# The next layer's modulation in halves of the contraction during gate-and-up, with a ring of five weight slots

## What was changed

Layer 1's modulation moves from layer 0's down phase into its gate-and-up phase. Each dot product is cut into two halves of 512 elements, so there are 96 items of two half dot products; the second half adds to the result of the first. Groups 2 to 21 have up to five places for an item on VectorE. The weights come through SyncE's queue, in two slots of half the size. The tiles for the condition rows and these weights lie where two slots of wr were; wr is used as a ring of five, in the down phase too, and in both layers. A high half then waits for the product five before its own. The gains of layer 1's norms are made at step 8 of the down phase instead of its end.

```diff
         s8 = ExitStack()
         sb("s8_at", [P, 2 * KC * P], F32, s8)
         gs_up = sb("gs_up", [P, 8, 2, HALF], F32R, s8)
-        crow_f = sb("crow_f", [P, 2, D_MODEL], F32, s8)
-        wada_f = sb("wada_f", [P, 2, D_MODEL], F32, s8)
-        dots = sb("dots", [P, D_MODEL], mybir.dt.bfloat16, s8)
+        s8.close()
+        s8 = ExitStack()
+        sb("s10_at", [P, 2 * KC * P + 3 * 2 * KH * HALF + 5 * 2 * KH * P], F32, s8)
+        crow_f = sb("crow_f", [P, 2, KH * P], F32, s8)
...
-        SLOT = {i: n for n, i in enumerate(ORDERS[1])}
+        RING = 5
+
+        def w_slot(f, i):
+
+            return order_of(0).index(i) if f == 0 else (nth(f, i) - 8) % RING
+
+        def d_slot(st):
+
+            return (7 * (FC - 1) + st) % RING
+
+        def slot_free(n):
+
+            return n + (1 if n < RING else 8 - RING)
 
...
+        ITEMS = 2 * 48
+
+        def items_at(f, place):
+
+            if 2 <= f <= 11:
+                n = 5 * (f - 2) + place
+                return (n,) if n < ITEMS // 2 else ()
+            n = ITEMS // 2 + 5 * (f - 12) + place - 1
+            return (n,) if f >= 12 and ITEMS // 2 <= n < ITEMS else ()
 
...
+                def load_half(n):
+
+                    h, m = n // 48, n % 48
+                    if n % 48 == 0:
+                        if h:
+                            sp.wait_ge(adao_used.sem, LATE + n)
+                        else:
+                            sp.wait_ge(f_pr.sem, f_pr.at(l, 7))
+                        sp.dma_start(crow_f[:, :, :], crow_d[:, :, h * KH * P:(h + 1) * KH * P]).then_inc(crow_o_in.sem, 16)
+                    elif n >= 2:
+                        sp.wait_ge(adao_used.sem, LATE + n - 1)
+                    sp.dma_start(wada_f[:, n % 2], wada_c[:, m, h * KH * P:(h + 1) * KH * P]).then_inc(next_in[n % 2].sem, 16)
+
                 for f in range(FC):
 
                     if f >= 1 and f + 2 < FC:
                         sp.wait_ge(f_wlo.sem, f_wlo.at(l, low_nth(f, 4)))
                         load_raw(f + 2)
-                    if f:
-                        store(f - 1)
+                    for place in range(5):
+                        if l + 1 < DEPTH:
+                            for n in items_at(f, place):
+                                if n + 2 < ITEMS:
+                                    load_half(n + 2)
+                        if f and place == 0:
+                            store(f - 1)
+                    if f == 1 and l + 1 < DEPTH:
+                        load_half(0)
+                        load_half(1)
 
                 def load_d(st):
 
...
                         ks = slice(k * P, (k + 1) * P)
                         for n, (w, a) in enumerate(((0, 0), (0, 1), (1, 0))):
                             for j in range(2):
-                                mm = MM(ps[:, bank + j, 0:QC], wr[:, SLOT[i], w, ks], t[:, a, k, j * QC:(j + 1) * QC],
+                                mm = MM(ps[:, bank + j, 0:QC], wr[:, w_slot(f, i), w, ks], t[:, a, k, j * QC:(j + 1) * QC],
                                         start=(first and k == 0 and n == 0), stop=(k == KH - 1 and n == 2), skip_group_check=True)
                     mm.then_inc(f_pr.sem, 1)
 
...
                         src = sums_of(f, SUM_OF[i])
                         act.wait_ge(f_s.sem, f_s.at(l, 2 * f + (1 if i in (5, 6) else 2)))
                     if f:
-                        act.wait_ge(f_pr.sem, f_pr.at(l, nth(f - 1, i)))
-                    A(wr[:, SLOT[i], 0, :], src, ACT.Copy).then_inc(f_whi.sem, 1)
+                        act.wait_ge(f_pr.sem, f_pr.at(l, slot_free(nth(f, i) - 8)))
+                    A(wr[:, w_slot(f, i), 0, :], src, ACT.Copy).then_inc(f_whi.sem, 1)
 
                 for n in range(16, 24):
                     if n + 2 < 24:
...
                 def d_high(st):
 
                     act.wait_ge(d_in[st % 4].sem, d_in[st % 4].at(l, d_landed(st)))
-                    if st >= 4:
-                        act.wait_ge(f_pr.sem, f_pr.at(l, 7 * FC + st - 3))
-                    else:
-                        act.wait_ge(f_pr.sem, f_pr.at(l, nth(FC - 1, ORDERS[1][st])))
-                    A(wr[:, st % 4, 0, :], d_raw(st), ACT.Copy).then_inc(f_whi.sem, 1)
+                    act.wait_ge(f_pr.sem, f_pr.at(l, slot_free(7 * (FC - 1) + st)))
+                    A(wr[:, d_slot(st), 0, :], d_raw(st), ACT.Copy).then_inc(f_whi.sem, 1)
 
                 def g_high(n):
 
...
                     if following:
                         weight_high(f + 1, 5)
                     silu1(f)
+                    if l + 1 < DEPTH and f in (1, 11):
+                        act.wait_ge(crow_o_in.sem, 32 if f == 1 else 48)
+                        A(crow_f[:, :, :], crow_f[:, :, :], ACT.Silu).then_inc(crow_o_ok.sem, 1)
                     if following:
                         for i in (2, 7, 3):
                             weight_high(f + 1, i)
 
                 for st in range(STEPS_D):
                     d_high(st)
-                    if st == 8 and l + 1 < DEPTH:
-                        act.wait_ge(crow_o_in.sem, 32)
-                        A(crow_f[:, :, :], crow_f[:, :, :], ACT.Silu).then_inc(crow_o_ok.sem, 1)
...
                     if src is None:
                         src = sums_of(f, SUM_OF[i])
                     dve.wait_ge(f_whi.sem, f_whi.at(l, nth(f, i)))
-                    TT(wr[:, SLOT[i], 1, :], src, wr[:, SLOT[i], 0, :].bitcast(F32), ALU.subtract).then_inc(f_wlo.sem, 1)
+                    TT(wr[:, w_slot(f, i), 1, :], src, wr[:, w_slot(f, i), 0, :].bitcast(F32), ALU.subtract).then_inc(f_wlo.sem, 1)
 
                 dve.wait_ge(x_back.sem, x_back.at(l, 16))
                 def residual(dst, bank0, gate, sem, last):
...
                     TT(g, g, v_sg1, ALU.mult).then_inc(f_ev.sem, 1)
+
+                def next_modulation(n):
+
+                    h, m = n // 48, n % 48
+                    if n == 0:
+                        dve.wait_ge(vec_in.sem, vec_in.at(l + 1, 16))
+                    if m == 0:
+                        dve.wait_ge(crow_o_ok.sem, 2 + h)
+                    dve.wait_ge(next_in[n % 2].sem, 16 * (n // 2 + 1))
+                    for s in range(2):
+                        if s:
+                            own.settle()
+                        else:
+                            dve.wait_ge(adao_used.sem, LATE + n)
+                        at0 = mods[:, l + 1, m, s:s + 1] if h else vecs[:, V_BADA + m:V_BADA + m + 1]
+                        ins = V.tensor_tensor_reduce(z[:, :, KH * P:HALF], wada_f[:, n % 2, :].rearrange("p (c n) -> p c n", c=KC),
+                                                     crow_f[:, s, :].rearrange("p (c n) -> p c n", c=KC), 1.0, at0,
+                                                     ALU.mult, ALU.add, mods[:, l + 1, m, s:s + 1])
+                        if s:
+                            ins.then_inc(adao_used.sem, 1)
+                        else:
+                            own.inc(ins)
+
+                def extra(f, place):
+
+                    if l + 1 < DEPTH:
+                        for n in items_at(f, place):
+                            next_modulation(n)
 
                 scaled(0, 0, 0)
                 scaled(0, 0, 1)
                     if following:
                         weight_low(f + 1, 1)
                         weight_sums(f + 1, 0)
+                    extra(f, 0)
                     middle(f)
+                    extra(f, 1)
                     if following:
                         weight_low(f + 1, 6)
+                    extra(f, 2)
+                    if following:
                         weight_low(f + 1, 5)
+                    extra(f, 3)
+                    if following:
                         weight_low(f + 1, 2)
                         weight_sums(f + 1, 1)
                     upper(f)
                     if following:
                         weight_low(f + 1, 7)
                     gate2(f)
+                    extra(f, 4)
                     if following:
                         weight_low(f + 1, 3)
 
                 def d_low(st):
 
                     dve.wait_ge(f_whi.sem, f_whi.at(l, d_nth(st) - 28))
-                    TT(wr[:, st % 4, 1, :], d_raw(st), wr[:, st % 4, 0, :].bitcast(F32), ALU.subtract).then_inc(f_wlo.sem, 1)
+                    TT(wr[:, d_slot(st), 1, :], d_raw(st), wr[:, d_slot(st), 0, :].bitcast(F32), ALU.subtract).then_inc(f_wlo.sem, 1)
 
                 def g_low(n):
 
...
                                 ins = STT(xo[:, at0 + a0:at0 + a1], ps[:, bank, a0:a1], gate[:, s:s + 1], xo[:, at0 + a0:at0 + a1], ALU.mult, ALU.add)
                             ins.then_inc(f_res.sem, 1)
 
-                def next_modulation(m):
-
-                    if m == 0:
-                        dve.wait_ge(vec_in.sem, vec_in.at(l + 1, 16))
-                        dve.wait_ge(crow_o_ok.sem, 2)
-                    dve.wait_ge(next_in[m % 2].sem, 16 * (m // 2 + 1))
```

(34 more changed lines are left out.)

## What the kernel has to compute

```python
def trunk_layer(x, cond, p, ctx):
    sh1, sc1, g1, sh2, sc2, g2 = jnp.split(jax.nn.silu(cond) @ p['w_ada'] + p['b_ada'], 6, axis=-1)
    h = rmsnorm(x, p['norm1_g']) * (1 + sc1) + sh1
    ...
    x = x + g1 * mix
    h2 = rmsnorm(x, p['norm2_g']) * (1 + sc2) + sh2
    gu = h2 @ p['ffn_w_gu']
    x = x + g2 * ((jax.nn.silu(gu[..., :D_FF]) * gu[..., D_FF:]) @ p['ffn_w_down'])
    return x, (ckv, krope, st_f, st_b)
```

## Where the time went without the edit

| | us |
|---|---|
| Median of three runs | 3414.81 (3406.81 to 3417.32) |
| Profiled execution, its own time | 3412.83 |
| Span of the profile | 3411.0 |
| TensorE matmul busy | 3207.2 (94%) |
| VectorE busy | 1959.9 (57%) |
| ACT busy | 1185.4 (35%) |
| GpSimd busy | 491.7 (14%) |
| One dot product of 1024 (line 2670), 96 of them | 1.284, its read 0.083 |
| Mean granted TensorE clock | 0.957 of full speed |

### Profiler output for the unedited kernel

One profiled execution on the slowest core, in us unless ns is written; L12 is line 12 of the kernel. 1 busy time (PEld: TensorE's weight loads), 2 busy tenths in 40 slices (PEclk: granted clock), 3 DMA queues, 4 the chain that ended last, 5 costly groups with the idle time before them and its releaser, 6 DMA issues.

```text
span 3411.0 us, 49405 instructions
## 1 busy us (share of the span) xinstructions
PE 3207.2 (94%) x20482; PEld 2902.6 (85%) x20482; DVE 1959.9 (57%) x3055; ACT 1185.4 (35%) x1940; POOL 491.7 (14%) x374
## 2 busy tenths in 40 slices
PE   5999999999699999987989999999997999999999
PEld 4998766669599999987979987666696999999999
DVE  5894745547865555489645947455416555554432
ACT  3222445552432232232132224455525322223321
POOL 0010322222011111101000103222220111111000
PEclk7997999999799999999999979899998999999999
DMA  6310000015222222377531100000210222223642
GB/s 262 97 36 1 12 5 5 3 74 189 85 72 77 78 78 78 122 245 258 161 118 47 36 1 13 4 5 3 81 72 33 90 61 76 78 78 127 191 143 98
DMA packets 98670, 280.76 MB, mean 82 GB/s; under 512 B 9424, under 2 KB 12944, under 8 KB 93968
## 3 DMA queue, kind: packets, MB, share of 16 engines
q1 hardware_dynamic: 91536, 252.44, 22.2%
q0 software_dynamic: 6912, 25.17, 2.6%
HBM read 227.60 MB, written 49.98 MB: 81 GB/s over the span
## 4 chain that ended last, share of the span: by engine, by line
PE 77%; DVE 13%; ACT 4%; DMA 4%; issue 2%; POOL 0%; SPq 0%; DVEq 0%; ACTq 0%
PE ps L1391 28%; PE ps L913 11%; PE ps L1422 10%; PE ps L1304 7%; DVE dots L2670 3%; DVE dots_o L2489 2%; PE ps L1269 2%; PE ps L1138 2%; PE ps L1291 2%; PE ps L1290 2%; PE ps L1292 2%; DMA wada_f<-wada_c 2%; PE ps L1080 1%; PE ps L1040 1%; DVE pmx L2379 1%
## 5 line engine op out<-in xcount | busy, mean ns | idle before, releaser
L1391 PE MATMUL ps<-t_low,wr 128*128 128x288 f32 x4224 | 582.4, 300 | 20.7 <-ACT diag L1860 10.8
L1391 PEld LDWEIGHTS ps<-t_low,wr 128*128 128x128 f32 x4224 | 576.6, 192 | 22.0 <-issue 16.6
L1391 PE MATMUL ps<-t_up,wr 128*128 128x288 f32 x3168 | 440.1, 300 | 19.1 <-DVE t_up L2517 10.8
L1391 PEld LDWEIGHTS ps<-t_up,wr 128*128 128x128 f32 x3168 | 432.5, 192 | 24.0 <-issue 14.7
L913 PE MATMUL ps<-a_hi,w_halves 128*128 128x384 f32 x1992 | 411.9, 338 | 13.9 <-DVE a_lo L2034 6.2
L1422 PE MATMUL ps<-gs_low,wr 128*128 128x288 f32 x2688 | 367.6, 298 | 22.3 <-DVE z L2659 10.2
L1422 PEld LDWEIGHTS ps<-gs_low,wr 128*128 128x128 f32 x2688 | 360.9, 190 | 28.2 <-DVE wr L2637 13.9
L913 PEld LDWEIGHTS ps<-a_hi,w_halves 128*128 128x128 f32 x1992 | 349.2, 188 | 24.7 <-DVE a_lo L2034 8.1
L2379 DVE TENSOR_REDUCE pmx<-ps 128x1 f32<-128x384 f32 (+1 forms) x400 | 213.7, 542 | 175.3 <-PE ps L1269 171.4
L1304 PE MATMUL ps<-pt,va 128*128 128x512 f32 (+1 forms) x608 | 302.2, 579 | 0.0
L2465 DVE TENSOR_TENSOR wr<-z,wr 128x512 fp32r<-128x512 f32 x228 | 181.9, 799 | 187.9 <-ACT wr L1809 187.9
(11 more groups left out here) (308 smaller groups left out, 4518.2 us busy)
## 6 DMA issues: line engine op xcount, KB each, us to landing
f_raw<-wdn SPq DMA_DIRECT2D x176, 256.0 KB, 3.7
acts<-z SPq DMA_DIRECT2D x44, 576.0 KB, 7.1
f_raw<-wgu SPq DMA_DIRECT2D x24, 1024.0 KB, 6.0
wada_f<-wada_c POOLq DMA_DIRECT2D x48, 512.0 KB, 3.9
z<-wgu SPq DMA_DIRECT2D x20, 1024.0 KB, 6.4
w_raw<-win SPq DMA_DIRECT2D x32, 512.0 KB, 3.8
gs_low<-acts SPq DMA_DIRECT2D x56, 288.0 KB, 3.4
wada_o<-wada_b SPq DMA_DIRECT2D x24, 512.0 KB, 4.3
```

The source lines that it names most:

```text
L1391: mm = MM(ps[:, bank + j, 0:QC], wr[:, SLOT[i], w, ks], t[:, a, k, j * QC:(j + 1) * QC], start=(first and k == 0 and n == 0), stop=(k == K ...
```

## Timing with the edit

Run time went up by 11.5%.

The changed kernel takes 3801.93 us, median of four runs, against 3414.57 us: a ratio of 1.1147, 95% interval 1.1114 to 1.1179, 387 us slower. The prediction was 3680 us with a range to 3745 us: the right direction, and 122 us too little.

What follows compares the result with a forecast made beforehand. TensorE was taken to set the gate-and-up time, busy 449 of 450 us. Waits of 278 us plus 30 for dot products, less 45 returned in the down phase, gave +263 to +270: 3680 us, range 3625 to 3745.

Steps and rivals of the forecast that it cites:

- The mechanism of the waits: Gate-and-up, both layers: three TensorE releases queue on VectorE behind weight work, 6.8 us a group over 20 groups, 136 to 140 us per layer.
- the upper sum: Gate-and-up: releases a group's last product; stands behind weight 2's low half and two weight sums, idling TensorE 3.7 us per group.
- up1: Gate-and-up: product 6 waits for it; it stands behind weight 3's low half, whose high half waits for product 1; 2.4 us.
- the middle sum: Gate-and-up: stands behind weight 1 and two sums after product 5, so comes about 0.7 us late for product 7.
- the dot products ahead of it: Layer 0's gate-and-up: a dot-product pair delays the middle sum, with reads about 1.6 us, over 19 groups 30 us.
- the prediction's sum: Whole kernel: 278 + 30 - 45, given as +263 to +270 us.
- The return in the down phase: Layer 0's down phase: without dot products it runs at layer 1's pace, returning at most about 47 us, counted as 45.
- the step from waits to time: Whole kernel: TensorE's idle time in gate-and-up, 278 us, was added to the kernel time as it stood.

## Afterwards

### Why the kernel became slower, and where the prediction fell short

**The main cause** is the order of VectorE's program behind a shorter ring. With five slots a weight's high half waits for the product five before its own, two products later than with seven. The low halves and weight sums that need these high halves stood in VectorE's program ahead of three sums that TensorE waits for, and VectorE came to the sums only after them. So TensorE waited for work that it needed behind work that it did not need yet. The ring of five alone, without the moved modulation, took 3796.27 us against 3412.9 us; with the same ring and the moved modulation, but the sums that TensorE waits for ahead of the weight work, the kernel took 3367.48 us. In the changed kernel 278.5 us of such waits and 158.6 us that came with them, less 47.7 us returned in layer 0's down phase, make up the 387 us to within 3 us.

**The mechanism of the waits was right, and their sizes were close.** The prediction named three waits of TensorE in each group: 3.7 us for the upper sum, 2.4 us for up1, 0.7 us for the middle sum. They measured 3.5, 2.27 and 0.42 us in layer 1. In layer 0 the wait for the middle sum grew by 26 us in all, where 30 were forecast for the dot products ahead of it. Forecast for both layers 308 us (278 for the waits and 30 for the dot products), measured 278.5 us. (The upper end of the prediction's sum, +270 us, follows from no term: with 140 us a layer it is +265.)

**The return in the down phase was right.** 45 us were forecast from layer 1's pace; layer 0's down phase fell from 331.1 to 283.4 us, 47.7 us.

**What failed is the step from waits to time.** The sum counted only the idle time, and let every product after a wait take 3.2 us. It had no term for the clock. TensorE's clock fell with the waits: granted 0.87 in layer 0 and 0.90 in layer 1 where it had been 1.00, and after a wait of 2.27 us a product took 4.85 us at a granted clock of 0.50 in its first three us. The two gate-and-up phases grew by 437.1 us, 158.6 us more than these waits. Counted from the start of one matmul to the next, some 140 us of that are slower matmuls; the rest lies mostly at the edges of the waits, about 0.15 us each. With the upper sum alone moved ahead of the weight work, waits of 140 us went and the kernel became 208 us faster; with up1 alone moved ahead, 95 us of waits went and 145 us of time. So a us of wait removed brought about 1.5 us. The Trainium skill, TensorE: Matmul & The Clock Gate, section "HAM oscillation — how this bites in real kernels", says that a kernel which waits for its data between short stretches of matmuls pays the clock's transition again at every stretch. The trace agrees in part: the products behind 35 of the 42 waits for up1 were slow, and those behind the other seven ran at full pace.

**The loss by clock does not add up wait by wait.** A product at 4.85 instead of 3.20 us costs 1.65 us. If each of the 42 waits for up1 cost that, moving up1 ahead would have saved 69 us of clock beside the 95, and it saved 50. The traces, counted from start to start, show why. In the changed kernel 35 of the 42 products behind these waits were slow, by some 1.5 us each, 54 us in all. So were those behind 34 of the 40 waits for the upper sum (70 us) and behind 10 of the 40 for the middle sum (17 us). With up1 moved ahead the 54 us went, and 15 of the 17; but now the products behind all 40 waits for the upper sum were slow, and they lost 89 us. So a wait's price depends on the waits around it. What decides whether the clock falls at a wait is not settled: in one group of layer 0 the matmuls after a 3.47 us wait ran at full pace and those after the next, of 2.27 us, did not.

**The moved dot products** cost 51 us in layer 0's gate-and-up phase, 762.8 against 711.8 us with the ring alone changed, which ate the 48 us of the down phase. That too was order and not work: with the sums ahead of the weight work, and the middle sum ahead of its dot products too, the phase with the same dot products took 519.6 us, against 518.5 us in the kernel before.

### What to carry to other kernels

When a buffer ring gets shorter, ask not only whether data still comes in time, but what stands behind the later wait on each engine that executes in order; work that releases the bottleneck goes ahead of preparations for later. Price a recurring wait of TensorE above its idle time: here a us of wait cost about 1.5 us. And look at the phase without the moved work: layer 1 got no moved dot product and still lost 192.8 us, which pointed to the ring.

### What the runs showed that was not expected

Waits of 2.27 us, once a group of some 28 us, were enough to keep bringing TensorE's clock down: with the upper sum moved ahead, only these and the short waits for the middle sum were left in layer 1, and the products behind 18 of the 21 were still slow, with 24 matmuls in 4.95 us. The waits of about 0.4 us for the middle sum, in the same layer, were not followed by a slow product.

With the sums ahead of the weight work, the 96 dot-product items fill VectorE to 363 of 450 us, with only short waits for their weights (3.7 us in all, in six places), and TensorE was still busy 449 of 450 us.
